# A rank-16 gate's first product: 32 rounded products against 16 float32 products in four column groups

### What is the reference?

```python
D_MODEL, SEQ, DEC_BATCH, DEC_SEQ = 2048, 256, 8, 8      # 256 + 64 = 320 tokens
HB, K_B, GATE_RANK, GATE_TAU = 4, 512, 16, 16.0
def layer(x, p, s0, g_pre, w_in, g_v, w_s, b_s, w_a2, b_a, g_o, w_pa, w_pb, w_o, g_post, w_pg, w_pe):
    xn = rms_norm(x, g_pre)
    u_a, v_a, z_a, q_b, k_b, v_b, z_b, a_lr, m_a, m_b = split_cols(xn @ w_in)     # a_lr: 16 columns
    v_a = rms_norm(v_a, g_v)
    y_a = chunk_spatial_gate(u_a, v_a, w_s, b_s) * jax.nn.silu(z_a)
    log_a = jax.nn.log_sigmoid((a_lr @ w_a2 + b_a).astype(jnp.float32)) / GATE_TAU
    q = q_b.reshape(B, L, HB, DK) * (DK ** -0.5)
    ...
    o, s_new = gla(q, k, v, log_a.reshape(B, L, HB, DK), s0)
    y_b = rms_norm(o, g_o).reshape(B, L, E_B) * jax.nn.silu(z_b)
    m = jax.nn.sigmoid(m_a) * (y_a @ w_pa) + jax.nn.sigmoid(m_b) * (y_b @ w_pb)
    h = x + rms_norm(m @ w_o, g_post)
    h = h + jax.nn.sigmoid(h @ w_pg) * (p @ w_pe)
    return h, s_new, v_a
```

### What does the change do?

The gate's 16 columns are padded with zeros to 32 and multiplied by the norm's gain `g_pre` in float32; they are neither rounded nor split. Behind all eight chunks, 16 float32 products of this weight and the raw x run in four column groups: channel group k goes to columns 32 (k mod 4) on, and its sums to the same 32 partitions of the bank. The four partial sums, now on 128 partitions, are scaled by the token's norm and added by the second product, for which `w_a2` is padded and repeated four times by the host.

```diff
-        wa2 = at("w_a2_sb", M0 + 7 * slot, [2 * RANK, HB * DK])
-        alr = at("a_lr", M0 + 7 * slot + 2 * KB, [2 * RANK, T])
+        wa2 = at("w_a2_sb", M0 + 7 * slot, [P, HB * DK])
+        alr = at("a_lr", M0 + 7 * slot + 2 * KB, [P, T])
...
-        wr_raw = at("w_alr_raw", Y0 + 25 * KB, [P, KX, RANK])
-        wr = at("w_alr_parts", Y0 + 26 * KB, [P, KX, 2 * RANK], F32R)
+        wr_raw = at("w_alr_raw", Y0 + 25 * KB, [P, KX, BLK])
+        wr = at("w_alr_scaled", Y0 + 27 * KB, [P, KX, BLK])
...
                 if u == 5:
-                    for dst, name in ((con, "consts"), (wst, "w_s_t"), (wsb, "w_s_dec"), (bs, "b_s_rows")):
+                    for dst, name in ((con, "consts"), (wa2, "w_a2_rows"), (wst, "w_s_t"), (wsb, "w_s_dec"),
+                                      (bs, "b_s_rows")):
                         sp.dma_start(dst[:], A[name]).then_inc(consts_loaded, 16)
-                    for n in range(2):
-                        sp.dma_start(wa2[RANK * n:RANK * n + RANK, :], A["w_a2"]).then_inc(consts_loaded, 16)
...
-                if c == 1:
-                    act.wait_ge(alrw_loaded, 16)
-                    act.activation(wr[:, :, 0:RANK], wr_raw[:], ACT.Copy).then_inc(alr_hi, 1)
...
                 if c == 1:
-                    dve.wait_ge(alr_hi, 1)
-                    dve.tensor_tensor(wr[:, :, RANK:2 * RANK], wr_raw[:], wr[:, :, 0:RANK].bitcast(F32),
-                                      ALU.subtract).then_inc(alr_lo, 1)
+                    dve.wait_ge(alrw_loaded, 16)
+                    dve.wait_ge(par_loaded, 16)
+                    dve.tensor_tensor(wr[:], wr_raw[:], par[:, C_GPRE:C_GPRE + KX].unsqueeze(2).to_broadcast([P, KX, BLK]),
+                                      ALU.mult).then_inc(alrw_ready, 1)
...
-                    dve.tensor_tensor(alr[:, :], bank[4][0:2 * RANK, 0:T], r_tok[0:2 * RANK, :], ALU.mult)\
+                    dve.tensor_tensor(alr[:, :], bank[4][:, 0:T], r_tok[:, :], ALU.mult)\
                        .then_inc(alr_ready, 1)
...
-            def rank_part(k):
-
-                pe.matmul(bank[4][0:2 * RANK, 0:T], wr[:, k, :], xhi[:, k, :], start=k == 0, stop=False)
-                return pe.matmul(bank[4][0:2 * RANK, 0:T], wr[:, k, :], xlo[:, k, :], start=False, stop=k == KX - 1)
+            def rank_parts():
+
+                groups = P // BLK
+                for k0 in range(0, KX, groups):
+                    for g in range(groups):
+                        m = pe.matmul(bank[4][BLK * g:BLK * (g + 1), 0:T], wr[:, k0 + g, :], x_sb[:, k0 + g, :],
+                                      start=k0 == 0, stop=k0 == KX - groups)
+                return m
...
                 m.then_inc(units_used, 1)
-                if c == 1:
-                    pe.wait_ge(alr_lo, 1)
-                    rank_part(0)
-                    rank_part(1)
-                if c:
-                    rank_part(2 * c)
-                    m = rank_part(2 * c + 1)
-            m.then_inc(alr_done, 1)
+            pe.wait_ge(alrw_ready, 1)
+            rank_parts().then_inc(alr_done, 1)
...
-        "w_alr": np.ascontiguousarray(w_in[:, lr:lr + RANK].reshape(KX, P, RANK).transpose(1, 0, 2)),
+        "w_alr": np.concatenate([w_in[:, lr:lr + RANK].reshape(KX, P, RANK).transpose(1, 0, 2),
+                                 np.zeros((P, KX, BLK - RANK), f32)], axis=2),
...
-        "w_a2": np.ascontiguousarray(a["w_a2"][0]),
+        "w_a2_rows": np.concatenate([a["w_a2"][0], np.zeros((BLK - RANK, HB * DK), f32)] * (P // BLK)),
```

More of the change, by code:

```diff
@@ L236, in build @@
         acc_read = sem("acc_read")
-        alr_hi, alr_lo = sem("alr_hi"), sem("alr_lo")
+        alrw_ready = sem("alrw_ready")
         x_rounded, x_split = sem("x_rounded"), sem("x_split")
@@ L690, in _ @@
             dve.tensor_tensor(squares[:, 0, :], squares[:, 0, :], squares[:, 1, :], ALU.add).then_inc(sq_ready, 1)
-            dve.wait_ge(consts_loaded, 16 * 6)
+            dve.wait_ge(consts_loaded, 16 * 5)
             r = r_tok[:, :]
@@ L1037, in _ @@
                 pool.memset(x[:], 0.0).then_inc(att_zeroed, 1)
-            pool.wait_ge(consts_loaded, 16 * 6)
+            pool.wait_ge(consts_loaded, 16 * 5)
             for w, n in ((wst, CHUNK), (wsb, DEC)):
@@ L1174, in _ @@
                 m.then_inc(units_used, 1)
-                if c == 1:
-                    pe.wait_ge(alr_lo, 1)
-                    rank_part(0)
-                    rank_part(1)
-                if c:
-                    rank_part(2 * c)
-                    m = rank_part(2 * c + 1)
-            m.then_inc(alr_done, 1)
-            pe.wait_ge(consts_loaded, 16 * 6)
+            pe.wait_ge(alrw_ready, 1)
+            rank_parts().then_inc(alr_done, 1)
+            pe.wait_ge(consts_loaded, 16 * 5)
             pe.wait_ge(sq_ready, 1)
```

### Where does the old version spend its time?

How to read it: one execution, slowest core, us unless ns; L and a number is a source line. 1 busy time by engine, 2 the same in 40 slices (tenths; PEclk the granted TensorE clock), 3 DMA queues, 4 the chain that set the end, 5 groups by cost and what they waited for, 6 DMA issues and landing times.

```text
span 994.8 us, 17403 instructions
## 1 busy us (share of the span) xinstructions
PE 986.7 (99%) x6684; PEld 973.5 (98%) x6684; DVE 530.7 (53%) x691; ACT 414.8 (42%) x515; POOL 108.0 (11%) x102
## 2 busy tenths in 40 slices
PE   8999999999999999999999999999999999999998
PEld 6999999999999999999999999999999999999998
DVE  6658634326674558644454444444445444596442
ACT  7445325434344334534344443434433222364331
POOL 0000000101115264000000000000001333100000
PEclk9999999999999999999999999999999999999999
DMA  9535433346755334444444444444447444435541
GB/s 318 177 97 183 148 122 106 128 157 195 232 200 159 106 116 145 154 159 150 150 149 143 162 146 156 148 148 145 148 150 267 148 148 148 149 121 194 175 167 40
DMA packets 52823, 155.47 MB, mean 156 GB/s; under 512 B 6225, under 2 KB 17425, under 8 KB 52785
## 3 DMA queue, kind: packets, MB, share of 16 engines
q1 hardware_dynamic: 39744, 140.19, 42.2%
q10 hardware_dynamic: 13040, 14.75, 4.4%
HBM read 147.32 MB, written 7.60 MB: 156 GB/s over the span
## 4 chain that ended last, share of the span: by engine, by line
PE 98%; DMA 1%; SPq 0%; ACT 0%; DVE 0%; issue 0%; DVEq 0%; ACTq 0%
PE bank L1115 28%; PE bank L1117 28%; PE bank L1116 28%; PE bank L1417 1%; PE bank L1411 1%; PE bank L1414 1%; PE bank L1164 1%; PE bank L1167 1%; PE bank L1173 1%; DMA w_raw<-in_w_units 1%; PE bank L1295 1%; PE bank L1286 1%; PE bank L1206 1%; PE bank L1141 0%; PE bank L1143 0%; PE bank L1142 0%
## 5 line engine op out<-in xcount | busy, mean ns | idle before, releaser
L640 DVE TENSOR_TENSOR w_lo<-w_raw,w_hi 128x1024 fp32r<-128x1024 f32 x252 | 314.6, 1252 | 388.8 <-ACT w_hi L344 221.3
L1115 PE MATMUL bank<-x_hi,w_hi 128*128 128x320 f32 x1216 | 378.2, 311 | 0.0
L1116 PE MATMUL bank<-x_lo,w_hi 128*128 128x320 f32 x1216 | 375.9, 309 | 0.0
L1117 PE MATMUL bank<-x_hi,w_lo 128*128 128x320 f32 x1216 | 375.9, 309 | 0.0
L344 ACT ACTIVATE w_hi<-w_raw 128x1024 fp32r<-128x1024 f32 x148 | 155.9, 1058 | 268.0 <-PE bank L1117 250.3
L1115 PEld LDWEIGHTS bank<-x_hi,w_hi 128*128 128x128 f32 x1216 | 228.5, 188 | 1.2 <-issue 0.6
L1116 PEld LDWEIGHTS bank<-x_lo,w_hi 128*128 128x128 f32 x1216 | 228.6, 188 | 0.1
L1117 PEld LDWEIGHTS bank<-x_hi,w_lo 128*128 128x128 f32 x1216 | 228.4, 188 | 0.0
L544 ACT ACTIVATE w_hi<-w_raw 128x1024 fp32r<-128x1024 f32 x96 | 101.7, 1059 | 104.9 <-PE bank L1117 104.8
L1115 PE MATMUL bank<-m_hi,w_hi 128*128 128x320 f32 x448 | 138.4, 309 | 0.0
L1116 PE MATMUL bank<-m_lo,w_hi 128*128 128x320 f32 x448 | 138.4, 309 | 0.0
(11 more groups left out here) (235 smaller groups left out, 995.4 us busy)
## 6 DMA issues: line engine op xcount, KB each, us to landing
w_raw<-in_w_units SPq DMA_DIRECT2D x259, 512.0 KB, 3.3
state_dec<-in_s ACTq DMA_DIRECT2D x8, 512.0 KB, 6.1
out_st_dec<-state_dec ACTq DMA_DIRECT2D x8, 512.0 KB, 4.6
h<-in_x_t ACTq DMA_DIRECT2D x4, 640.0 KB, 6.7
out_y<-pe_out ACTq DMA_DIRECT2D x16, 160.0 KB, 2.1
x_sb<-in_x_t SPq DMA_DIRECT2D x7, 320.0 KB, 8.2
w_raw<-in_w_units SPq DMA_DIRECT2D x2, 256.0 KB, 3.9
out_st_prompt<-state ACTq DMA_DIRECT2D x1, 512.0 KB, 3.0
```

The lines of the kernel that those rows point to most:

```text
L640: dve.tensor_tensor(wlo[:, q], raw[:, q], whi[:, q].bitcast(F32), ALU.subtract).then_inc(lo_ready, 1)
L1115: pe.matmul(acc, h, hi[:, k0 + k, :], start=first and k == 0, stop=False)
L1116: pe.matmul(acc, h, lo[:, k0 + k, :], start=False, stop=False)
L1117: m = pe.matmul(acc, l, hi[:, k0 + k, :], start=False, stop=last and k == UK - 1)
```

### How long did it take before?

| | |
|---|---|
| median of three runs | 996.51 us |
| profiled execution, its own time | 996.54 us |
| its span | 994.8 us |
| TensorE busy | 986.7 us (99%) |
| VectorE, ScalarE, GpSimd busy | 53%, 42%, 11% |
| chain that ended last, on TensorE | 98% |
| DMA in the first of the 40 slices | 318 GB/s |

### What was expected?

The prediction took TensorE, busy for 99% of the span, as the bound. It summed -4.65 + 4.3 + 0.4 and 0.15 for starting the block to +0.2 us, giving 996.7 us, range 994.2 to 1001.0.

### What happened to the run time?

Change in run time: -0.31%.

The kernel after takes 992.51 us (median of seven runs, 990.67 to 993.97), beside 996.29 us for the kernel before in the same comparison; the ratio is 0.9969, 95% interval 0.9957 to 0.9981. In a second comparison, with 12 runs of the same kernel after and 23 of before, the ratio is 0.9979 (0.9968 to 0.9991), 992.53 us beside 995.01 us.

A forecast was written before the change was run, and what follows sets the result against it.

The forecast's parts named there:

- TensorE's stream decides: At the start, the first four blocks run back to back on TensorE; its added or removed work moves the end one for one.
- the removed part: At the start, 32 rounded narrow products of 0.145 us each leave TensorE's stream: -4.65 us.
- the records start in program order: In the 16 float32 products, only one product's second record overlaps the next's first: 16 x 0.27 = 4.3 us, taken as likeliest.
- The full-overlap case: In the 16 float32 products, all four column groups run fully side by side: 4 x 0.53 = 2.1 us, time 994.5 us.
- 0.15 us for starting the block: At the start of the float32 block on TensorE, a cost of 0.15 us added to the sum.
- the second product: Behind the scaled partial sums, the product with `w_a2` keeps its four float32 products, with no change in the sum.
- 0.4 us for the larger weight transfer: Ahead of the second wave's inputs, the padded weight moves 128 KB more at 318 GB/s: 0.4 us longer.

### Why was the prediction wrong?

- **What was right: TensorE's stream decides, and the removed part.** The prediction said that at the start everything taken from TensorE moves the end one for one, and that the 32 rounded narrow products cost 4.65 us. The chain is on TensorE for 99% after the change, the stream differs by 2.58 us in the traces, and the time by 2.4 to 2.5 us when executions with the same clock are compared. In the kernel before with its 32 products merely put behind the input chunks they took 4.7 us in one run, and the times stayed near 993.3 and 994.9 us, two levels of the kernel before.
- **The step that failed: "the records start in program order".** The prediction took a float32 product for two records of 0.27 us, let the second wait for the first in its column group, and concluded that it holds up the next group, so that only two records run at once and the 16 products take 4.3 us. In the trace four records start within 0.02 us of each other, and again four 0.27 us later: the other groups do not wait behind a group's second record. The 16 products take 2.48 us with their edges, against 8.5 us end to end. This is the main cause of the gain. With nothing changed but the order, all four products of a group before the next group's, the block took 5.79 us and the times rose by 3.1 us, back to the level of the kernel before (996.3 us, ratio 1.001). With two products of a group in a row the block stayed at 2.40 us from first start to last end, against 2.36. The three orders fit a queue for each column group with one record running and three waiting; that reason is inferred, the side-by-side running is measured.
- **In-order starts.** The Trainium skill (TensorE: Matmul & The Clock Gate, Part 3, "The mechanism") says that matmuls are strictly first in, first out, in start and in end. By that rule the block would be the 4.3 us of the prediction, if a product's two records are issued one behind the other; the measured 2.48 us decide against it for float32 products in column groups. The same part has column groups run side by side, 2.38 times faster with three tiles; the trace agrees that they do, with 8.5 / 2.48 = 3.4 times for four, where the 8.5 us are an estimate from 16 x 0.53.
- **The full-overlap case was in the text, with 994.5 us, and was priced a little short.** It was given as 4 x 0.53 = 2.1 us with 0.15 us for starting the block, and the block measured 2.48: its eight bunches take 2.20, about 0.09 us stand ahead of them, 0.09 behind them, and the norm's float32 product behind it holds TensorE for 0.63 us in place of 0.53. What these edges come from is open. The rounded narrow products of the kernel before stand between wide ones too and lost nothing (eight of them 1.16 us), so the change of width alone is not it.
- **A term that was missed: the second product.** The prediction kept the product with `w_a2` at its old cost. With four partial sums it works over 128 rows in place of 32 and takes 0.39 us less of the stream. When the kernel after used only 32 rows there, which leaves three of the four partial sums out, the stretch took 2.83 us again in place of 2.44, and the times rose by about 0.3 us.
- **A term that the runs do not bear out: 0.4 us for the larger weight transfer.** The rounding of the second chunk's weights, which starts behind their arrival, began at 10.29 to 11.07 us (mean 10.62) in the five profiled executions with the padded weight and at 10.15 to 10.61 us (mean 10.43) in the three without. That is 0.2 us on average, in a spread of 0.8 us within the former, so a delay is neither shown nor excluded. In the first profile of the kernel after it would have cost nothing: its slow products filled the stream until the second chunk's began at 11.90 us.
- **The sum as measured** is -4.67 + 2.48 - 0.39 = -2.58 us, where the prediction had +0.2. Taken from the 996.51 us of before it gives 993.9 us, just below the predicted range of 994.2 to 1001.0. The remaining 1.4 us down to 992.51 are luck with the clock: the seven runs of the kernel before were all on the two upper of its three levels (994.9 and 996.4 us), three of the seven of after on its lowest. In a second comparison the medians were 995.01 and 992.53 us.

### What carries over to other kernels?

A narrow stationary operand (here 16 columns padded to 32) can have plain float32 at less than the cost of the two rounded products for each channel group that it replaces (2.48 us against 4.67), if its contraction is spread over four column groups and a later product adds the partial sums. Interleave the groups, since four products (eight records) of one group in a row lost more than the whole gain. A later product that sums them over all 128 rows is not dearer than one over 32, here even 0.39 us cheaper between full-array neighbours. Where a change is worth 0.2% and the clock moves the time in steps of 0.16%, compare level with level, and repeat the kernel before until its levels are known.

### What did the runs show of the hardware that was not expected?

- Float32 products in different column groups started 7 ns apart although each is two records. With two products of a group in a row (four records) the block took 2.40 us from first start to last end, with four in a row (eight records) 5.66 us, and there the next group's first record started together with the fifth.
- Four float32 products over 32 rows between full-array products took 0.39 us more than over 128 rows; their start stood 0.24 us behind that of the product ahead, in place of 0.15.
- A fall of TensorE's granted clock from 2.4 to 1.2 GHz cost about 1.65 us each: two profiled executions of the same kernel before have spans of 991.5 us without a loss from either and 994.8 us with one behind the first wait and one in the attention stage. With two products of a column group in a row, a fall about twice as long in the attention stage alone put the time on the upper level (994.06 us). In the windows of the kernel after, the granted clock (third number from the end) of 140 to 145 us is 0.66:

```profile
140.00:145.00 5.00, 5.00 (x26) 4.63 (x26) 1.36 (x7) 0.00 (x0) 0.90 (x1) 0.66 0.00 0
```

TensorE was busy for all of those 5 us, and no wait stands in its records near there, so this fall came without an idle stretch ahead of it.
